# Writing a chunk's first approximation across the partition halves, and turning it right behind the last correction of group 0

**Profiler page.** The page is one execution under the profiler, slowest core; times in us unless marked ns, Lnnn a source line. Parts: engine busy times, 40 slices in busy tenths (PEclk is TensorE's granted clock), DMA queues, the critical chain, the costliest instruction groups (busy, mean ns, idle before and its releaser), DMA issues.

```text
span 1540.6 us, 39334 instructions
## 1 busy us (share of the span) xinstructions
PE 1472.9 (96%) x16450; PEld 1382.4 (90%) x16450; DVE 864.8 (56%) x1483; ACT 689.8 (45%) x1113; POOL 126.6 (8%) x267
## 2 busy tenths in 40 slices
PE   8999988778999999999999999999999999999998
PEld 8899877677899999999999999955699999999886
DVE  5678744453657676675333454466456766765222
ACT  5556333444444444443223687367535444443111
POOL 1450393040000000000000000000000000000000
PEclk9999999999999999999999999999999999999999
DMA  5223000001132332323322222310033233233331
GB/s 159 69 60 93 22 4 4 5 5 34 56 92 86 95 90 87 95 82 109 98 75 76 82 82 82 123 61 1 15 96 94 84 95 95 83 95 108 94 94 73
DMA packets 210749, 113.67 MB, mean 74 GB/s; under 512 B 8032, under 2 KB 207410, under 8 KB 210642
## 3 DMA queue, kind: packets, MB, share of 16 engines
q1 hardware_dynamic: 210034, 109.93, 24.7%
q10 hardware_dynamic: 608, 2.16, 0.4%
HBM read 109.95 MB, written 2.13 MB: 73 GB/s over the span
## 4 chain that ended last, share of the span: by engine, by line
PE 89%; DVE 4%; ACT 3%; issue 3%; SPq 1%; DMA 0%; DVEq 0%; ACTq 0%
PE BK L684 86%; PE BK L1268 2%; ACT XB L1326 1%; DVE ALL L1836 1%; ACT PTT L1326 1%; DVE SS L1836 1%; SPq L401 0%; ACT ALL L1326 0%; ACT L1326 0%; DVE TM L1836 0%; PE BK L1202 0%; DVE WLO L1836 0%; DMA GLW<-in_s_glu_w_dram 0%; DMA PRAW<-in_ffn_conv_b_dram 0%; DVE PB L1836 0%
## 5 line engine op out<-in xcount | busy, mean ns | idle before, releaser
L1836 DVE TENSOR_TENSOR WLO<-RAW,WHI 128x1024 fp32r<-128x1024 f32 (+1 forms) x182 | 236.1, 1297 | 132.5 <-ACT WHI L1326 131.5
L1326 ACT ACTIVATE WHI<-RAW 128x1024 fp32r<-128x1024 f32 (+1 forms) x182 | 202.7, 1114 | 222.0 <-PE BK L684 221.9
L684 PE MATMUL BK<-YNH,WLO 128*128 128x264 f32 (+1 forms) x1216 | 247.6, 285 | 0.0
L684 PE MATMUL BK<-YNH,WHI 128*128 128x264 f32 (+1 forms) x1216 | 247.1, 284 | 0.0
L684 PE MATMUL BK<-YNL,WHI 128*128 128x264 f32 (+1 forms) x1216 | 246.3, 284 | 0.0
L684 PE MATMUL BK<-XNH,WHI 128*128 128x258 f32 (+1 forms) x1056 | 216.7, 286 | 0.6 <-DVE XNL L1843 0.6
L684 PE MATMUL BK<-XNH,WLO 128*128 128x258 f32 (+1 forms) x1056 | 213.7, 284 | 0.0
L684 PE MATMUL BK<-XNL,WHI 128*128 128x258 f32 (+1 forms) x1056 | 213.1, 283 | 0.0
L684 PEld LDWEIGHTS BK<-YNH,WHI 128*128 128x128 f32 x1216 | 189.6, 189 | 0.3 <-issue 0.2
L684 PEld LDWEIGHTS BK<-YNH,WLO 128*128 128x128 f32 x1216 | 188.5, 189 | 0.0
L684 PEld LDWEIGHTS BK<-YNL,WHI 128*128 128x128 f32 x1216 | 187.8, 188 | 0.0
(11 more groups left out here) (303 smaller groups left out, 2270.3 us busy)
## 6 DMA issues: line engine op xcount, KB each, us to landing
RAW<-in_ffn_w_up_dram SPq DMA_DIRECT2D x88, 512.0 KB, 3.9
RAW<-in_ffn_w_down_dram SPq DMA_DIRECT2D x32, 704.0 KB, 4.7
RAW<-in_odd_w_in_dram SPq DMA_DIRECT2D x24, 512.0 KB, 3.8
RAW<-in_even_w_in_dram SPq DMA_DIRECT2D x22, 512.0 KB, 3.9
CB<-cum_dram SPq DMA_DIRECT2D x8, 528.0 KB, 8.2
RAW<-in_even_w_out_dram SPq DMA_DIRECT2D x8, 512.0 KB, 4.0
RAW<-in_odd_w_out_dram SPq DMA_DIRECT2D x8, 512.0 KB, 4.0
XIN<-in_x_dram ACTq DMA_DIRECT2D x4, 512.0 KB, 5.3
```

Of the source, the lines that this page charges most:

```text
L684: return pe.matmul(o, l, r, start=start, stop=stop, skip_group_check=check)
L1326: return nc.scalar.activation(o, i, f, **kw)
L1836: return nc.vector.tensor_tensor(o, x, y, op)
```

**Timings so far.**

| what | value |
|---|---|
| median of 3 runs | 1540.81 us (1540.46 to 1542.52) |
| the profiled execution: its time, its span | 1542.28 us, 1540.6 us |
| granted TensorE clock, mean | 0.993 |
| PE busy | 1472.9 us (96%) |
| DVE busy | 864.8 us (56%) |
| ACT busy | 689.8 us (45%) |
| first and last use of XB | 183.5 us, 368.1 us |

**Computes.**

```python
def rwkv7_step(state, inp):
    r_t, w_t, k_t, v_t, kk_t, ka_t = inp
    sa = jnp.einsum('bhvk,bhk->bhv', state, -kk_t)
    state = (state * w_t[:, :, None, :] + sa[..., None] * ka_t[:, :, None, :]
             + v_t[..., None] * k_t[:, :, None, :])
    return state, jnp.einsum('bhvk,bhk->bhv', state, r_t)
```

**Patch.** VectorE writes the first approximation in two instructions, each from one half of the partitions to the other half, as the straight form (index 1) of XB. TensorE no longer copies the straight form into the other half; it makes the turned form alone, with 6 matmuls for a group where there were 12. ScalarE copies only that form, 192 columns where it copied 384. Group 0's turn for the next chunk, and ScalarE's copy of it, stand right behind group 0's correction of level 4, ahead of group 1's; its wait asks for one copy less, since the straight form is no longer written to the bank that the last correction uses. Group 1's turn stays where it was.

```diff
 def transposed(c, g):                                    # TensorE
-    pe.wait_ge(S(f"x0{g}"), c + 1)
+    pe.wait_ge(S(f"x0{g}"), 2 * (c + 1))
     if c:
-        pe.wait_ge(S(f"x_up{g}"), (LEVELS + 1) * c)
+        pe.wait_ge(S(f"x_up{g}"), (LEVELS + 1) * c - 1)
     for q in range(G3):
-        for h in HEADS:
-            mm(BK[h, 2 + 2 * g, C * (G3 + q):C * (G3 + q) + C], XB[h, c % 2, g, 1, q, :], IDENT[h, h])
         for h, o in CROSS:
-            x = mm(BK[o, 3 + 2 * g, C * (G3 + q):C * (G3 + q) + C], IDENT[h, h], XB[h, c % 2, g, 1, q, :])
+            x = mm(BK[h, 2 + 2 * g, C * (G3 + q):C * (G3 + q) + C], XB[o, c % 2, g, 1, q, :], IDENT[o, o])
     x.then_inc(S(f"x_mm{g}"), 1)
...
             corrected(c, n, g, n == levels - 1)
+            if n == LEVELS - 1 and g == 0:
+                transposed(c + 1, 0)
...
     if not short:
-        transposed(c + 1, 0)
         if c + 2 < CHUNKS:
             products(c + 2, 0, 0, 2)
         transposed(c + 1, 1)
...
 def first(c, g):                                         # ScalarE
     act.wait_ge(S(f"x_mm{g}"), (LEVELS + 1) * c + 1)
-    fn(both(XB[:, c % 2, g]), BK[:, 2 + 2 * g:4 + 2 * g, G3 * C:2 * G3 * C], ACT.Copy).then_inc(S(f"x_up{g}"), 1)
+    fn(XB[:, c % 2, g, 0, :, :], cols(2 + 2 * g, G3), ACT.Copy).then_inc(S(f"x_up{g}"), 1)
...
             corrected(c, n, g, n == levels - 1)
+            if n == LEVELS - 1 and g == 0:
+                first(c + 1, 0)
...
     removed(c, 1)
     if not short:
-        first(c + 1, 0)
         taken(c + 1, 5)
         first(c + 1, 1)
...
-    tt(XB[:, c % 2, g, 1, :, :], AT[:, c % 2, q, :], over(M1T[:, :]), ALU.mult).then_inc(S(f"x0{g}"), 1)   # VectorE
+    for h, o in CROSS:
+        tt(XB[o, c % 2, g, 1, :, :], AT[h, c % 2, q, :], M1T[h, :].unsqueeze(1).to_broadcast([C, G3, C]),
+           ALU.mult).then_inc(S(f"x0{g}"), 1)
```

**Predicted.** TensorE was taken as a chain of short waits, with VectorE becoming the limit at boundaries. Gains of 1.8 us, perhaps 0.5 at the first, less about 0.4 before chunk 0, net about 1.7: 1539.2 us, 8 in 10 between 1536.0 and 1541.3.

**Effect.** The edit hardly moved the run time (+0.24%).

The changed kernel takes 1544.45 us, median of 21 runs (1540.92 to 1548.38); the kernel before, beside it, 1540.81 us (1537.72 to 1545.61). The ratio is 1.0024, 95% interval 1.0016 to 1.0032: slower by 3.6 us, where 1539.2 us was forecast. Executions of one and the same kernel differ by 7 us (mean granted clock 0.998 in the shortest, 0.993 in the longest); the profiled one took 1547.26 us. So times are judged by medians and ratios, and the trace is asked where the engines wait.

What follows compares the result with a forecast made beforehand.

Steps and rivals of the forecast that it cites:

- Eight boundaries alike, 0.23 us of gain each.: Boundaries between chunks: TensorE's first residue of group 1 starts 0.23 us earlier; eight give 1.8 us.
- Before chunk 0 nothing hides the extra VectorE instructions, about 0.4 us.: Ahead of chunk 0: the extra VectorE instructions are not hidden and cost about 0.4 us.
- The spacing of 0.27 us between VectorE's two writes.: Boundary from chunk 3 to 4: the two half-partition XB writes start 0.27 us apart, the second ending near 271.57.
- The gain at the boundary worked out.: Boundary from chunk 3 to 4: turn 0.20 us later, ScalarE's copy 0.33 us instead of 0.49, residue 0.23 us earlier.
- VectorE becomes the limit.: At a boundary: TensorE reaches group 1's turn some 0.4 us earlier, but most goes into a new wait for VectorE.
- Against it, writes 0.6 us apart, 1542.5 us.: Writes longer or 0.6 us apart: boundaries lose 0.1 us or more each; with fourth-level products delayed, kernel near 1542.5 us.

**Why the prediction was wrong.**

The main cause of the loss is the second VectorE write of a first approximation where GpSimd works at the same time, above all in chunk 0, where it delays the first mask by 1.3 us. The change done in chunk 0 alone makes the kernel slower by 0.22% (0.11 to 0.33), which is 3.4 us; in chunks 2, 3 and 7 alone by 0.14% (0.03 to 0.24), 2.2 us; in the five chunks whose writes mostly meet no long GpSimd work it is worth 0.15% (0.00 to 0.29), 2.3 us of gain. These add up to a loss of 0.21%, and the whole change was measured at 0.24% (0.16 to 0.32).

That it is the write, and not the rest of the change, is shown by the kernel before with each write done twice and nothing else changed: 1.0028 (1.0015 to 1.0040). That GpSimd stretches the writes is shown by the traces: in the changed kernel, a pair of writes beside GpSimd took 1.34 to 2.54 us; with GpSimd made to wait for VectorE's writes, 16 of the 18 pairs took 0.74 us, and that kernel, with every chunk done the new way, is at 0.9984 (0.9970 to 0.9997) of the kernel before. How much of its time is owed to the second write and how much to GpSimd's waits as such is not shown, since the kernel before was not run with these waits.

Point by point:

- **Eight boundaries alike, 0.23 us of gain each.** This is the step that failed. The prediction worked out one boundary, chunk 3 to 4, and took eight like it. There GpSimd was idle and a write took 0.36 us. Into chunks 2, 3 and 7 GpSimd's work falls beside the writes: the kernel before already showed 1.03 us for the same instruction in chunk 3 and 1.26 in chunk 7, and in the changed kernel a pair of writes took 2.54 us in chunks 2 and 7. With the change in these three chunks alone there was a loss of 2.2 us in place of a gain.
- **"Before chunk 0 nothing hides the extra VectorE instructions, about 0.4 us."** This is the term that was mis-sized, and the largest. The place was right; but the write already took 0.66 us there in the kernel before, and two more of them delay the first mask by 1.3 us (5.47 us behind the first write, then 6.79; with GpSimd kept apart 5.45). Measured by itself the term is 3.4 us (1.7 to 5.1).
- **The spacing of 0.27 us between VectorE's two writes.** It was read from two instructions on the same partitions. A pair whose outputs lie on different halves takes 0.74 us, 0.38 apart; with both writes on all 128 partitions the pair took 0.63.
- **The gain at the boundary worked out.** The turn came 0.33 us later instead of 0.20, and of the 0.23 us about 0.02 was left; over the quiet chunks a gain is there, 2.3 us for five, its interval reaching to nothing.
- **"VectorE becomes the limit."** Right in direction: TensorE's waits for the first approximation rose from 0.5 to 5.5 us in the profiled executions, but at chunks 0, 2, 7 and 8. **"Against it, writes 0.6 us apart, 1542.5 us."** This was near the mechanism, without its reason, and too cheap.

What is not the main cause: the new place of group 0's turn (put back, still 1.0016, 1.0003 to 1.0029; and both the writes done twice and chunk 0 alone lose with the old place). The clock at about half behind the wait for the gate's weights (with that wait filled with matmuls the clock stayed at full and the ratio was 1.0025). The collision of chunk 2's writes with GpSimd's rotation, 2.45 us of wait in the profiled execution (rotation held back, 1.0023).

What stays open:

- Chunk 0's 3.4 us (1.7 to 5.1; by the two medians 2.3) are more than the 1.3 us seen at its first mask, and how the rest comes about was not found. Single traces, whose executions differ by up to 7 us, do not show it: TensorE's standstills that the profile gives no reason for come to between 16.5 and 26.2 us in the eleven traces, and two of the kernels that are faster than the one before have 22.5 and 22.7 us of them.
- The ratios add up by one division only. With chunk 0 alone put back the kernel is at 0.9983 (0.9968 to 0.9998), though a wait of 2.3 us at chunk 7 remains. With 1.0022 for chunk 0 alone that adds up to a loss of 0.05%, not 0.24, which the intervals just allow; that chunk 0 costs more when the other chunks are done the new way is not excluded.
- The wait for the gate's weights was 1.10 us before and 2.33 after, and long in every trace with all chunks new. The transfer took 4.8 to 5.0 us there and 3.4 to 4.4 elsewhere. Why was not found, and how much of the loss it makes is not shown.

**What to carry to other kernels.**

Work that moves to VectorE is priced by the same instruction's slowest row, not its median, wherever GpSimd has work in the same stretch, and the first round of a pipeline, which has no earlier round to hide in, is worked out by itself. One good boundary says nothing of the others until the spread of the durations is looked at. And where executions spread by more than the question, do the change in one chunk or in a few, and in the rest without them as well: one division added up here, the other only within its intervals, and the waits of single traces did not.

**What the runs showed of the hardware.**

VectorE's instruction with two SBUF inputs was stretched by GpSimd: 0.36 us alone, 0.66 us beside GpSimd instructions of 0.73, 1.27 us beside those of 1.2 to 1.3. The products MQA, which read one input from PSUM, took 0.42 us at 182.46 with GpSimd at work and 0.42 us at 268.86 without (kernel after). The Trainium skill, SBUF — State Buffer, Who interferes with whom, says that a VectorE instruction with two SBUF inputs contends with a GpSimd instruction that reads SBUF, and that one with at most one SBUF input, outside the 2-port modes, does not; these durations agree.

Two writes to different halves of the partitions took 0.74 us as a pair, two to the same partitions 0.63. The Trainium skill, VectorE: DVE Perf Modes, Two Vector instructions with no wait between them, gives as a model that an instruction is held until the earlier ones have finished where an input or its output starts in another quadrant than the last one did; the pairs agree. Inputs and outputs both change halves in this pair, so it doesn't tell which of them holds it. Half the partitions saved nothing: a write of 64x192 took 0.35 us, one of 128x192 0.36.

TensorE's stream of small matmuls stands still for reasons that the profile doesn't show, 18.5 us in 24 places of the kernel before and 20.5 us in 25 of the kernel after.
